# A two-block network on one core: experts, w_out and the v and z projections in 512-column matmuls, expert results scattered by token

## What was changed

Six things change together. Gate and up of an expert stand side by side in one tile of 512 columns, and so do pairs of tiles of w_out and of v and z. Raw expert weights have six buffers in place of four, and the order of loads, splits and PE work in the expert loop is another. The slot of each row is found tile by tile while w_out runs. Gathers skip empty slots, and the results leave by an indirect store of the filled rows to row 2 x token + choice, so the second block reads them with plain loads. v and z are computed token tile by token tile in the norm stage of the second block, z and v at once, no longer at a stride. The lo part of the down weights has its own function on VectorE.

The expert stage:

```diff
+    wat = {x: i for i, x in enumerate(worder)}
+    NW = len(worder)
+    NR = 6
+    wsrc = {"g": a["w_exp_gate"], "u": a["w_exp_up"], "d": a["w_exp_down"]}
+    wE_raw = [sb(f"wE_raw{i}", [P, 8, 256], F32, (79 + 8 * i) * KB) for i in range(NR)]
+    GU = [[sb(f"GU{x}{i}", [P, 8, 512], F32R, (127 + 32 * i + 16 * x) * KB) for x in range(2)] for i in range(2)]
+    DN = [[sb(f"DN{x}{i}", [P, 8, 256], F32R, (47 + 16 * i + 8 * x) * KB) for x in range(2)] for i in range(2)]
...
+    def wE_split_lo(i):
+        kind, e = worder[i]
+        dve.wait_ge(*at("gu_hi", 2 * e + 1 + (kind == "u")))
+        dve.tensor_tensor(wE_part(i, 1), wE_raw[i % NR][:], wE_part(i, 0), ALU.subtract).then_inc(*up("gu_lo"))
+    def down_lo(e):
+        i = wat["d", e]
+        dve.wait_ge(*at("d_hi", e + 1))
+        dve.tensor_tensor(DN[e % 2][1][:], wE_raw[i % NR][:], DN[e % 2][0][:], ALU.subtract).then_inc(*up("d_lo"))
+    xg = [sb(f"xg{i}", [P, D], F32, (15 + 4 * i) * KB) for i in range(3)]
+    ya = [sb(f"ya{i}", [P, D], F32, (27 + 4 * i) * KB) for i in range(2)]
+    sgm = [sb(f"sgm{i}", [P, 256], F32, (35 + i) * KB) for i in range(2)]
+    aT = [[sb(f"aT{x}{i}", [P, 2, P], F32R, (37 + 2 * i + x) * KB) for x in range(2)] for i in range(2)]
+    xT = [[sb(f"xT{x}{i}", [P, KC, P], F32R, (191 + 8 * i + 4 * x) * KB) for x in range(2)] for i in range(2)]
+    TERMS = ((0, 0), (0, 1), (1, 0))
+    def gather(buf, j):
+        return pool.indirect_dma_start(xg[buf][:], None, h2d, bass.IndirectOffsetOnAxis(gath[:, j:j + 1], 0),
+                                       bounds_check=T - 1, oob_is_err=False)
+    def scatter(buf, j):
+        return pool.indirect_dma_start(yd, bass.IndirectOffsetOnAxis(scat[:, j:j + 1], 0), ya[buf][:], None,
+                                       bounds_check=2 * T - 1, oob_is_err=False)
...
+        def fetch(e):
+            if e >= 3:
+                pool.wait_ge(*at("e_turn", e - 2))
+            gather(e % 3, e).then_inc(*up(f"xg{e % 3}", 16))
...
+        pool.wait_ge(*at("xg_clear", 3))
+        pool.wait_ge(*at("slots", 1))
         for e in range(3):
-            gather(e)
-        for e in range(NE + 1):
-            if e >= 1:
-                pool.wait_ge(*at("ya_hi", e))
-                pool.wait_ge(*at("ya_lo", e))
-                pool.dma_start(yd[(e - 1) * P:e * P, :], ya[(e - 1) % 2][:]).then_inc(*up(f"ya{(e - 1) % 2}", 16))
-            if e + 3 < NE:
-                gather(e + 3)
+            fetch(e)
+        fetch(3)
+        for e in range(NE + 2):
+            if e >= 2:
+                pool.wait_ge(*at("ya_hi", e - 1))
+                pool.wait_ge(*at("ya_lo", e - 1))
+                scatter(e % 2, e - 2).then_inc(*up(f"ya{e % 2}", 16))
+            if e + 4 < NE:
+                fetch(e + 4)
...
-            for s, kind in enumerate("gu"):
-                i = wat[kind, e]
-                pe.wait_ge(*at("wE_lo", i + 1))
-                parts = (wE_hi[i % 5], wE_lo[i % 5])
-                for k in range(KC):
-                    for j, (x, w) in enumerate(TERMS):
-                        last = pe.matmul(ps[:, 2 + q, s * 256:s * 256 + 256], xT[q][x][:, k, :], parts[w][:, k, :],
-                                         start=(k == 0 and j == 0), stop=(k == KC - 1 and j == 2))
-                last.then_inc(*up("e_up"))
+            pe.wait_ge(*at("gu_lo", 2 * e + 2))
+            for k in range(KC):
+                for j, (x, w) in enumerate(TERMS):
+                    last = pe.matmul(ps[:, 2 + q, :], xT[q][x][:, k, :], GU[q][w][:, k, :],
+                                     start=(k == 0 and j == 0), stop=(k == KC - 1 and j == 2))
+            last.then_inc(*up("e_up"))
...
         gate_up(0)
         for e in range(NE + 1):
+            if e + 2 < NE:
+                turn(e + 2)
             if e + 1 < NE:
                 gate_up(e + 1)
             if e < NE:
                 act_turn(e)
-            if e + 2 < NE:
-                turn(e + 2)
             if e >= 1:
                 down(e - 1)
...
         times_up(0)
-        for e in range(NE + 1):
-            for i in splits[e]:
-                wE_split_lo(i)
+        for e in range(NE + 2):
+            if e >= 2:
+                out_half(e - 2)
+            if e + 2 < NE:
+                turn_lo(e + 2)
+                wE_split_lo(wat["g", e + 2])
+                wE_split_lo(wat["u", e + 2])
             if e + 1 < NE:
                 times_up(e + 1)
             if e < NE:
                 act_lo(e)
-            if e + 2 < NE:
-                turn_lo(e + 2)
-            if e >= 1:
-                out_half(e - 1)
+            if e + 1 < NE:
+                down_lo(e + 1)
```

The w_out stage, tile by tile, with the slots (the old slot stage is gone):

```diff
+        def rank(i):
+            pe.wait_ge(*at("rt_cb", i + 1))
+            if i == 0:
+                pe.wait_ge(*at("upb", 2))
+            else:
+                pe.wait_ge(*at("ranked", 2 * i))
+            pe.matmul(rank_ps, upb[:], Mb[:, i, :], start=True, stop=False)
+            pe.matmul(rank_ps, oneb[:], Cb[:, i, :], start=False, stop=True).then_inc(*up("rank"))
+        def slot(i):
+            for j in range(2):
+                n = 2 * i + j
+                pe.wait_ge(*at("slot_hot", n + 1))
+                last = pe.matmul(slot_ps, inrow[:, n % 4, :], inblk[:, n % 4, :], start=(n == 0), stop=(n == 2 * NT - 1))
+            last.then_inc(*up("slot_mm"))
...
+            if i >= 2:
+                rank(i - 2)
+            if i >= 1:
+                turn(i - 1)
+            if i + lead < NT:
+                out_proj(i + lead, 0)
+            if i >= 1:
+                logits(i - 1)
+            if i >= 2:
+                slot(i - 2)
+        rank(NT - 1)
+        slot(NT - 1)
+        pe.matmul(count_ps, oneb[:], Cb[:, NT, :], start=True, stop=True).then_inc(*up("counted"))
...
+    def seats(i):
+        dve.wait_ge(*at("rank", i + 1))
+        if i >= 2:
+            dve.wait_ge(*at("slot_mm", i - 1))
+        for j in range(2):
+            dve.tensor_tensor_reduce(tmp[j][:], O12[j][:, i, :], rank_ps, 1.0, 0.0, ALU.mult, ALU.add,
+                                     r12[:, j, i:i + 1]).then_inc(*up("ranked"))
+        for j in range(2):
+            n = 2 * i + j
+            dve.tensor_scalar(inblk[:, n % 4, :], O12[j][:, i, :], sval[:, i, j:j + 1], None, ALU.mult).then_inc(*up("dve_step"))
+        for j in range(2):
+            n = 2 * i + j
+            dve.wait_ge(*at("ranked", n + 1))
+            dve.wait_ge(*at("dve_step", S.n["dve_step"]))
+            dve.tensor_scalar(inrow[:, n % 4, :], cs("iota"), r12[:, j, i:i + 1], None, ALU.is_equal).then_inc(*up("slot_hot"))
```

The norm stage of the second block, with v and z:

```diff
+    def nf_sp():
+        def y_load(i):
             if i >= 2:
-                pool.wait_ge(*at("x2", 2 * (i - 1)))
-            for j in range(2):
-                pool.indirect_dma_start(yg[j][i % 2][:], None, yd,
-                                        bass.IndirectOffsetOnAxis(dsti[:, i, j:j + 1], 0)).then_inc(*up(f"yg{j}{i % 2}", 16))
...
+        def product(g):
+            i, W = g // 2, (Wv, Wz)[g % 2]
+            if g >= 4:
+                pe.wait_ge(*at("vz_act", g - 3))
+            if g < 2:
+                pe.wait_ge(*at("wB_lo", 2 * g + 2))
+            pe.wait_ge(*at("k_lo", i + 1))
+            for k in range(KC):
+                for j, (x, w) in enumerate(TERMS):
+                    last = pe.matmul(ps[:, 4 + g % 4, :], H2[x][:, k, i * P:(i + 1) * P], W[w][:, k, :],
+                                     start=(k == 0 and j == 0), stop=(k == KC - 1 and j == 2))
+            last.then_inc(*up("vz_mm"))
+        turn(0)
+        for i in range(NT):
+            product(2 * i)
+            if i + 1 < NT:
+                turn(i + 1)
+            product(2 * i + 1)
...
-    def vz_pe():
-        for c in range(4):
-            pe.wait_ge(*at("wB_lo", 12 + c + 1))
-            for i in range(NT):
-                g = 8 * c + i
-                bk = (4 + g) % 8
-                if g >= 8:
-                    pe.wait_ge(*at("vz_act", g - 7))
-                elif g == 0:
-                    pe.wait_ge(*qk_end)
-                if c < 2:
-                    s0 = 512 * (i % 2) + i // 2
-                    last = mm3_tokens(wB_parts(12 + c), lambda x, k: H2[x][:, k, s0:s0 + 509:4], bk)
-                else:
-                    last = mm3_tokens(wB_parts(12 + c), lambda x, k: H2[x][:, k, i * P:(i + 1) * P], bk)
-                last.then_inc(*up("vz_mm"))
```

More of the change, by code:

```diff
@@ L119, in at, with agree @@
     def at(self, name, v):
-        return self.get(name), v + (GOES_ON[name][1] if name in GOES_ON else 0)
+        return self.get(name), v + self.start(name)
+    def agree(self):
+        for name, (old, last) in GOES_ON.items():
+            assert self.n[old] == last, (name, old, self.n[old])
 def fa(ap, dims):
@@ L859, in build @@
+    lg = ps[:, 7, 0:288].rearrange("p (i n) -> p i n", i=NT)
+    count_ps, rank_ps, slot_ps = ps[:, 7, 288:320], ps[:, 7, 320:352], ps[:, 6, 0:32]
+    ring = (0, 1, 2, 3)
+    lead = 3
```

(225 more changed lines are left out.)

842 lines of the change are left out of this document (381 added, 461 removed), and 11 rows, old and new, of the table GOES_ON.

## What the kernel has to compute

```python
def first_block(x, ...):
    h = rmsnorm(x, norm1_g)
    q, k, v, r, a_low, u_pool, gate_gla, gate_pool = split(h @ w_in)
    ...                                   # gated linear attention and pooling
    x = x + merged @ w_out                # 1024 x 1024
    h2 = rmsnorm(x, norm2_g)
    x = x + hier_moe(h2, ...)             # below
    return rmsnorm(x, norm_f_g)

def hier_moe(h, ...):   # 32 experts in 4 groups; each token takes 2 experts of one group
    ...                 # top-1 group, then top-2 experts: expert_ids, weights, token_ids
    ...                 # assignments sorted by expert into blocks of 128 rows
    def expert_block(args):               # w_gate, w_up: 1024 x 256, w_down: 256 x 1024
        xb, e = args
        return (silu(xb @ w_gate[e]) * (xb @ w_up[e])) @ w_down[e]
    y_rows = lax.map(expert_block, (x_blocks, block_e)).reshape(R, D)
    y_rows = y_rows * row_w[:, None]
    return zeros.at[row_token].add(y_rows)

def second_block(x, ...):
    h = rmsnorm_2(x, norm_w)
    u, g_b, g_c, z_conv, q, k, v, z_attn = split(h @ w_in_2)   # 8 x 512 columns
    y_conv = short_gated_conv(u, g_b, g_c, conv_w, conv_b) * silu(z_conv)
    ...                                   # q, k normed; windowed attention at 3 dilations
    y_attn = o * silu(z_attn)
    return x + concatenate([y_conv, y_attn]) @ w_out_2
```

## Baseline

| | |
|---|---|
| time, median of 3 runs | 2087.77 us |
| the 3 runs | 2094.36, 2087.77, 1975.57 us |
| time of the profiled execution | 2004.22 us |
| its span | 2002.4 us |
| mean granted TensorE clock | 0.921 |
| PE busy | 1759.0 us (88%) |
| PEld busy | 1480.6 us (74%) |
| DVE busy | 869.9 us (43%) |
| ACT busy | 637.5 us (32%) |
| POOL busy | 164.8 us (8%) |
| chain that ended last | PE 73%, DVE 10%, DMA 9%, issue 3%, ACT 3%, POOL 1% |

### One profiled run, no edit

How to read it: one execution, slowest core, us unless ns; L and a number is a source line. 1 busy time by engine, 2 the same in 40 slices (tenths; PEclk the granted TensorE clock), 3 DMA queues, 4 the chain that set the end, 5 groups by cost and what they waited for, 6 DMA issues and landing times.

```text
span 2002.4 us, 25970 instructions
## 1 busy us (share of the span) xinstructions
PE 1759.0 (88%) x11127; PEld 1480.6 (74%) x11127; DVE 869.9 (43%) x1234; ACT 637.5 (32%) x862; POOL 164.8 (8%) x213
## 2 busy tenths in 40 slices
PE   4999999989999958787888861799999799999999
PEld 3889888965779957776777750688877699555599
DVE  5142211143553567665677656532257300434421
ACT  4112422212121425554555534411121111333400
POOL 0100000000000000110111115100000001000011
PEclk9999999975999968988889985799999899999999
DMA  5242222200442128877887856222211122001162
GB/s 161 93 160 64 67 96 101 74 22 1 147 162 94 54 90 323 315 294 279 317 329 291 305 202 218 84 83 64 63 63 43 34 100 91 22 12 33 46 208 69
DMA packets 114704, 264.21 MB, mean 132 GB/s; under 512 B 10833, under 2 KB 76002, under 8 KB 102290
## 3 DMA queue, kind: packets, MB, share of 16 engines
q1 hardware_dynamic: 92898, 186.41, 26.8%
q0 software_dynamic: 21392, 75.01, 10.2%
q10 hardware_dynamic: 288, 0.97, 0.2%
HBM read 208.34 MB, written 54.03 MB: 131 GB/s over the span
## 4 chain that ended last, share of the span: by engine, by line
PE 73%; DVE 10%; DMA 9%; issue 3%; ACT 3%; POOL 1%; POOLq 0%; SPq 0%; ACTq 0%; DVEq 0%
PE ps L197 29%; PE ps L206 20%; DMA xg<-h2d,rowi 7%; PE ps L1270 4%; DVE wE_lo L1091 3%; PE ps L1910 3%; PE ps L1908 2%; PE ps L1920 2%; PE ps L1231 2%; PE ps L1935 1%; PE ps L622 1%; PE ps L1245 1%; PE ps L1938 1%; PE ps L628 1%; DVE rs L1806 1%
## 5 line engine op out<-in xcount | busy, mean ns | idle before, releaser
L1091 DVE TENSOR_TENSOR wE_lo<-wE_raw,wE_hi 128x2048 fp32r<-128x2048 f32 x96 | 214.8, 2288 | 56.4 <-ACT wE_hi L1087 56.1
L1245 PE MATMUL ps<-wE_hi,xT 128*128 128x256 f32 x1024 | 194.7, 288 | 6.5 <-DVE xT L1338 6.4
L1087 ACT ACTIVATE wE_hi<-wE_raw 128x2048 fp32r<-128x2048 f32 x96 | 177.2, 1905 | 8.1 <-PE ps L1245 3.4
L1245 PEld LDWEIGHTS ps<-wE_hi,xT 128*128 128x128 f32 x1024 | 165.0, 195 | 12.9 <-DVE xT L1338 12.2
L1245 PE MATMUL ps<-wE_lo,xT 128*128 128x256 f32 x512 | 146.6, 286 | 0.0
L197 PE MATMUL ps<-khi,wB_hi 128*128 128x512 f32 x384 | 125.2, 400 | 2.4 <-DVE klo L1629 2.4
L197 PE MATMUL ps<-hhi,wA_hi 128*128 128x512 f32 x400 | 126.2, 393 | 1.2 <-DVE ex L377 1.2
L197 PE MATMUL ps<-hlo,wA_hi 128*128 128x512 f32 x400 | 125.5, 391 | 0.0
L197 PE MATMUL ps<-hhi,wA_lo 128*128 128x512 f32 x400 | 125.1, 391 | 0.0
L197 PE MATMUL ps<-klo,wB_hi 128*128 128x512 f32 x384 | 122.5, 393 | 0.0
L197 PE MATMUL ps<-khi,wB_lo 128*128 128x512 f32 x384 | 122.1, 393 | 0.0
(11 more groups left out here) (337 smaller groups left out, 3800.3 us busy)
## 6 DMA issues: line engine op xcount, KB each, us to landing
wE_raw<-in_w_exp_gate SPq DMA_DIRECT2D x32, 1024.0 KB
wE_raw<-in_w_exp_up SPq DMA_DIRECT2D x32, 1024.0 KB
wE_raw<-in_w_exp_down SPq DMA_DIRECT2D x32, 1024.0 KB
wA_raw<-in_w_in SPq DMA_DIRECT2D x16, 1024.0 KB, 5.6
yd<-ya POOLq DMA_DIRECT2D x32, 512.0 KB, 4.0
sgd<-stage POOLq DMA_DIRECT2D x16, 512.0 KB, 2.9
sg<-sgd SPq DMA_DIRECT2D x16, 512.0 KB, 4.5
wB_raw<-in_w_in SPq DMA_DIRECT2D x16, 512.0 KB, 5.4
```

What stands on the lines that cost most here:

```text
L1087: act.activation(wE_hi[i % 5][:], wE_raw[i % 4][:], ACTF.Copy).then_inc(*up("wE_hi"))
L1091: dve.tensor_tensor(wE_lo[i % 5][:], wE_raw[i % 4][:], wE_hi[i % 5][:], ALU.subtract).then_inc(*up("wE_lo"))
L1245: last = pe.matmul(ps[:, 2 + q, s * 256:s * 256 + 256], xT[q][x][:, k, :], parts[w][:, k, :], start=(k == 0 and j == 0), stop=(k == KC - 1 ...
```

## Timing with the edit

New time over old: 0.9639, so faster.

The changed kernel takes 1914.77 us (median of 10 runs, 1910.32 to 1918.66). The kernel before took 1988.01 us (median of 10, 1975.57 to 2094.36). The ratio is 0.9639, with a 95% interval of 0.9614 to 0.9664: faster by 3.6%. Two of the ten executions of the kernel before, 2087.77 and 2094.36 us, stand apart from the other eight (1975.57 to 1997.59) and are left out of the ratio. The forecast was 1835 us within 1765 to 1925, and -195 us by its sum. The profiled spans give 2002.4 - 1913.0 = 89 us.

What follows compares the result with a forecast made beforehand. The kernel was taken as bound in turn by waits and TensorE; experts -70, slot stage -25, norms with v and z -90 and w_out -10 gave -195 us, 1805 for 2002; predicted 1835 us, 1765 to 1925.

Steps and rivals of the forecast that it cites:

- The strongest way to the other side: Experts, v and z: denser TensorE granted clock 0.59, about +310 us, time 2115 us; chance of slower 0.02.
- Experts: Expert stage: an expert costs TensorE's own work, 11.2 us, so 360 us for 431, -70.
- the gather's wait of some 8 us: Expert chain: gather of 7.58 us, issued two experts ahead, no longer holds up the eight transposes.
- Wider matmuls: Experts' gate and up: bring little alone, 24 of 512 columns 5.5 us, 48 of 256 columns 5.94.
- the transposes: Each expert: eight transposes counted at 1.97 us of the estimated 11.2 us.
- Norms with v and z: Norm stage of 92 us takes in v and z, 88 us of matmuls: together 135 us for 229, -90.
- the convolution's loss of 10 us: Convolution loses a head start of 10 us, counted within the -90 us for norms, v and z.
- The slot stage and w_out: Slot stage of 35 us shrinks to its tail and first gather, -25 us; w_out some 10 us by shorter stalls.

Runs made afterwards that it cites:

- light filling: Changed kernel with TensorE's 14.0 us idle time ahead of attention filled by 32 attention-like matmuls, results unused: 1810.59, 1916.17, 1811.44 and 1915.64 us.

## Review

### Why the prediction was wrong: attention lost its clock

**Main cause.** The change saves 192 us up to the start of attention and loses 102 us in attention. TensorE's granted clock falls from 1.00 to 0.50 in a nearly idle stretch that ends with a pause of 14.0 us. Attention starts at 0.50 and stays there up to its last 8 us: 2208 matmuls take 303 us for 201. With 60 dense matmuls whose results nothing uses put into that pause, and nothing else changed, attention took 196 us and the kernel 1813.72 us (ratio to the kernel before 0.9105, 0.9032 to 0.9178). With a burst of 48 dense matmuls after a quarter of attention, the clock rose from 0.50, the rest ran at 1.00 and the kernel took 1846.5 us (one execution). With such a pause put into the kernel before, ahead of its attention, the clock fell there too: in two executions it came back 50 us later (2022 and 2031 us), three others, without a trace, took 2101 to 2116 us.

**The step that failed.** The forecast summed what each changed stage saves and let every later stage keep its time: its term for attention was nothing, and the runs showed +102 us. It did not ask what else the v and z product did where it stood. Before, that product came right after the pause behind q and k, when the clock was 0.50. Its dense matmuls brought the clock to 0.95 in one window of 10 us and to 1.00 in the next, and attention took over at 1.00. The forecast moved the 137 us of v and z away and so put attention directly behind the pause. The trace of the kernel before has all of it: 0.50 ahead of v and z, 1.00 in them, 0.99 in attention. The forecast had a range up to 1925 us, but no term in it for this, so that 1914.77 us lies inside it is luck.

**The strongest way to the other side** was a loss of clock, but in the wrong place: in the experts and in v and z, because a denser TensorE would be granted less, priced at +310 us. The two stages that it went by, at 0.59 and 0.50, are those in which TensorE worked least (26 of 92 us and 13 of 35), so they say nothing against dense work. The price is also too high by its own numbers: the 350 us of the experts were already at 0.90, and (350 x 0.90 + 88)/0.59 is 683 us for 438, about +245. The clock of the experts in fact rose, 0.90 to 0.96, and that of norms with v and z was 0.88 where the norm stage alone had 0.59. Stages that got denser gained clock; the stage that lost its dense neighbour lost it.

The Trainium skill, "TensorE: Matmul & The Clock Gate", section "Part 1: The HAM clock gate", says that "the default state is throttled, and activity releases the throttle." This case agrees in part: 0.50 after a pause of 14.0 us, and back to 1.00 with dense matmuls. But in attention TensorE counts as busy for 298 of 303 us in the profile, and the clock is 0.50 in every window of 10 us from 1500 to 1800 us. Not every activity released it.

**Experts: direction and mechanism right, size too small.** Forecast 360 us for 431 (-70); measured 336. An expert was put at 11.2 us and took 336/32 = 10.5. The reason given was that the gather's wait of some 8 us leaves the chain once the gather is issued two experts ahead. With the gather issued one expert later and all else kept, the stage took 463 us at a clock of 0.85 and the kernel 2044.76 us. So the gain needs the lookahead. Wider matmuls were rightly put at next to nothing: 24 of 512 columns take 5.5 to 5.7 us in most experts of the trace after, 48 of 256 took 5.94. The term that was too large is the transposes, 1.97 us for eight. They were read behind a gather's wait, where the clock of the kernel before was 0.50. In the full swing of the changed kernel, at 1.00, they take 1.04 us, and an expert costs 9.37 us:

```profile
881.69 5.73 PE L1313 MATMUL ps<-GU,xT 128*128 128x512 f32 x24 [0.39 <-DVE GU L1241]
...
890.26 1.04 PE L1302 MATMUL ps<-cst,xg 128*128 128x128 f32 x8
891.06 5.73 PE L1313 MATMUL ps<-GU,xT 128*128 128x512 f32 x24
```

TensorE is then no longer the only limit. From 850 to 990 us it is busy for 137 of 140 us and the DMA engines have a share of 0.97.

**Norms with v and z: right in size, the reason not given.** Forecast 135 us for 229, the convolution's loss of 10 us in it; measured 124, with the convolution 8 us longer (188 to 196), 132 together. Where v and z stood before, their 768 matmuls took 136 us, and the new ones were priced at 88 by their number and width. The trace of the kernel before shows that the width has no part in that. The two rows are from the v part, which read its stationary operand at a stride of four tokens, and from the z part, which did not:

```profile
1640.00:1650.00 10.00, 10.00 (x45) 10.00 (x44) 0.00 (x0) 0.77 (x2) 1.08 (x2) 1.00 0.33 122
...
1660.00:1670.00 10.00, 10.00 (x86) 10.00 (x85) 1.87 (x1) 2.38 (x5) 2.08 (x4) 1.00 0.12 41
```

Both parts have matmuls of 256 columns at a clock of 1.00, 45 in 10 us with the stride and 86 without. At z's pace all 768 would take 768 x 10/86 = 89 us, an estimate, as much as the 384 wide ones were put at. So the saving in that product is the stride that is gone; no run tried it alone.

**The slot stage and w_out: wrong.** Forecast -25 and -10; measured +1 up to the first expert (752 to 753 us). The last w_out product ended at 718.0 us for 713.6 and the first gather was issued at 745.8 for 746.9, so from one to the other it is 27.8 us for 33.3. The slot arithmetic was only a small part of those 33 us: its 32 matmuls took 7.07 us. What remains is the chain of the last tiles, norm, transposes, logits and the routing steps on VectorE, and no slot matmul shortens it. In w_out there were no stalls to shorten: in the kernel before TensorE was busy for 97.7 of the 98 us from 616 us on. The changed kernel starts that product 5 us earlier (611.3 for 616.3 us) and ends it 4.4 us later, busy for 99.7 of 107 us. The clock was 0.73 from 700 to 724 us, and the last product of 24 matmuls took 7.67 us where the earlier ones took 5.47.

**The sum, corrected.** +1 up to the experts, -96, -105, +8, attention +102, final product +1: -89 us, as the spans show. Without the attention term it would be -191, against -195 forecast, and the kernel with the pause filled, 101 us faster than the changed one, bears that out. That the two are so close is partly luck: the experts gave 26 us more than forecast and the stages ahead of them 36 us less. The forecast's own arithmetic is off by a few us (135 for 229 is -94 and not -90, and -195 from 2002 is 1807 and not 1805), which changes nothing.

**What stays open.** Why the clock sometimes comes back by itself in attention: it did in two of five executions of the kernel before with the pause added, and by their times in none of twelve of the changed kernel (1910.32 to 1918.66 us, mean clocks 0.862 to 0.873). Nor is it known why one of four executions with the pause densely filled, and two of four with light filling, took 1911 to 1916 us; they left no trace. To put v and z themselves back behind the pause was not tried.

### What to carry to other kernels

When work is moved away from a place, look at the granted clock before it, in it and after it: dense matmuls behind a pause may be what gives the next, lighter stage its clock. Here a pause of 14 us cost 100 us behind it, and useless matmuls in the pause were worth more than the change itself (101 us against 89), in three executions of four. Useful ones such as v and z in that place would cost nothing extra, but that was not tried. For indirect gathers, first ask how many iterations ahead they are issued: in the new order of work one more was worth 127 us here, the width of the matmuls almost nothing. And a piece of the chain that is read behind a wait may have been taken at the lower clock: the transposes took 1.97 us there and 1.04 in full swing.

### What the runs showed of the hardware that was not expected

- The clock of one and the same stage has two lasting values. Attention issues about 75 matmuls in 10 us at 0.50 and about 115 at 1.00. In five of eight traces it kept the one it started with to the end or nearly: 1.00 in the kernel before and with either filling, 0.50 in the changed kernel (for 295 of 303 us) and with the late gather. It changed in the burst, and in the two traces of the kernel before with the pause.
- Times fall on two levels some 100 us apart with little between: 1811 and 1916 us (mean clocks 0.941 to 0.950 and 0.867) for the lightly filled pause. The kernel before shows the same: one execution at 2101.75 us and 0.858 among others of 1990 to 2013 us and 0.915 to 0.930, and 2087.77 and 2094.36 us in another ten. That this too was attention at 0.50 is possible by the sizes, but no trace of it was kept.
- Fewer bytes did not make a gather land sooner. The view of the gathered tile gives, for the kernel before (all 128 rows of a block) and for the changed kernel with the late gather (filled rows only):

```profile
DMA to landing us min/median/max: 4.4/5.9/11.4
```

```profile
DMA to landing us min/median/max: 4.0/8.2/11.3
```

The median rose from 5.9 to 8.2 us. The two kernels differ in more than the bytes, and what held the later ones up was not tried.
